# Expert weights loaded in quarters of a matrix instead of halves

## The edit

Each half is loaded by two transfers of 1 MB, with a semaphore for each quarter, and TensorE waits for a quarter at every second `k`. When a slot may be refilled is unchanged: by halves.

```diff
     def load_half(sp, j, e, h):
 
         s = j % 5
-        sp.dma_start(slots[s][:, 4 * h:4 * h + 4],
-                     i["w_" + KINDS[j % 3]][0, bass.ds(e, 1), 512 * h:512 * h + 512].rearrange("o (p t) n -> p (o t) n", t=4)
-                     ).then_inc(S[f"slot{s}{h}_in"], 16)
+        rows = i["w_" + KINDS[j % 3]][0, bass.ds(e, 1), 512 * h:512 * h + 512].rearrange("o (p t) n -> p (o t) n", t=4)
+        for q in range(2):
+            k = 4 * h + 2 * q
+            sp.dma_start(slots[s][:, k:k + 2], rows[:, 2 * q:2 * q + 2]).then_inc(S[f"slot{s}{k // 2}_in"], 16)
...
                 for k in range(KT):
-                    if k % 4 == 0:
-                        pe.wait_ge(S[f"slot{j % 5}{k // 4}_in"], (before + (j // 5 + 1)) * 16)
+                    if k % 2 == 0:
+                        pe.wait_ge(S[f"slot{j % 5}{k // 2}_in"], (before + (j // 5 + 1)) * 16)
```

## The program it belongs to

```python
def expert(args):
    xi, e = args
    gate = jnp.minimum(xi @ w_gate[e] + b_gate[e], SWIGLU_LIMIT)
    up = jnp.clip(xi @ w_up[e] + b_up[e], -SWIGLU_LIMIT, SWIGLU_LIMIT)
    return ((up + 1.0) * gate * jax.nn.sigmoid(SWIGLU_ALPHA * gate)) @ w_down[e] + b_down[e]
```

## Baseline

| | us |
|---|---|
| median of 3 runs | 1436.66 (1430.33 to 1439.42) |
| profiled execution, its own time | 1436.94 |
| its span | 1435.3 |
| TensorE matmuls busy | 1338.5 (93% of the span) |
| VectorE busy | 536.4 (37%) |
| ScalarE busy | 179.4 (13%) |

### Profiler output for the unedited kernel

How to read it: one execution, slowest core, us unless ns; L and a number is a source line. 1 busy time by engine, 2 the same in 40 slices (tenths; PEclk the granted TensorE clock), 3 DMA queues, 4 the chain that set the end, 5 groups by cost and what they waited for, 6 DMA issues and landing times.

```text
span 1435.3 us, 17319 instructions
## 1 busy us (share of the span) xinstructions
PE 1338.5 (93%) x6552; PEld 630.3 (44%) x6552; DVE 536.4 (37%) x1148; ACT 179.4 (13%) x404; POOL 85.9 (6%) x124
## 2 busy tenths in 40 slices
PE   7999999978889799999999999999999899998997
PEld 6774788965465533333333333333333233332332
DVE  3523986646622522322332332233223232232323
ACT  2333213114300100000000000000000000000000
POOL 0000003311200000000000000000000000000000
PEclk9998997996899689999999999999999999999999
DMA  7522983022898579999999999999999999999996
GB/s 231 204 82 81 361 298 119 32 60 69 252 335 381 205 293 422 426 426 426 427 428 427 426 427 428 427 428 428 427 427 427 428 428 428 426 427 427 428 428 258
DMA packets 73104, 484.59 MB, mean 338 GB/s; under 512 B 11987, under 2 KB 16603, under 8 KB 48352
## 3 DMA queue, kind: packets, MB, share of 16 engines
q1 hardware_dynamic: 57828, 450.77, 76.3%
q10 hardware_dynamic: 10356, 21.17, 4.1%
q0 software_dynamic: 4880, 12.11, 2.5%
HBM read 482.09 MB, written 5.92 MB: 340 GB/s over the span
## 4 chain that ended last, share of the span: by engine, by line
PE 38%; DMA 25%; DVE 3%; issue 0%; ACT 0%; DVEq 0%; ACTq 0%
PE bank L1835 30%; DMA wgx<-in_w_up 6%; DMA wux<-in_w_up 6%; DMA wd<-in_w_up 6%; DMA wg<-in_w_up 3%; DMA wu<-in_w_up 3%; PE bank L1845 2%; PE bank L1825 2%; PE bank L1902 1%; DVE sg L2005 1%; DVE sg L2002 1%; PE bank L1816 1%; PE bank L1878 1%; PE bank L1851 1%; PE bank L1861 0%; DVE xr L1962 0%
## 5 line engine op out<-in xcount | busy, mean ns | idle before, releaser
L505 PE MATMUL bank<-hT,wg 128*128 128x280 f32 x640 | 158.0, 407 | 1.1 <-DVE hT L634 1.1
L1962 DVE TENSOR_TENSOR xr<-xr,bank 128x512 f32<-128x512 f32 (+1 forms) x198 | 126.2, 677 | 40.3 <-PE bank L1845 36.6
L505 PEld LDWEIGHTS bank<-hT,wg 128*128 128x128 f32 x640 | 123.3, 194 | 32.5 <-issue 1.4
L1845 PE MATMUL bank<-sg,comb 64*128 64x512 f32 (+1 forms) x384 | 105.3, 626 | 0.8 <-ACT sg L1933 0.8
L1988 DVE COPY xT<-bank 128x512 f32<-128x512 f32 x32 | 22.1, 691 | 218.4 <-PE bank L1878 217.4
L1835 PE MATMUL bank<-wg,xT 128*64 128x512 f32 x416 | 94.6, 606 | 5.7 <-DMA wg<-in_w_up 5.7
L1835 PE MATMUL bank<-wgx,xT 128*64 128x512 f32 x416 | 92.8, 596 | 5.9 <-DMA wgx<-in_w_up 5.9
L1835 PE MATMUL bank<-wu,xT 128*64 128x512 f32 x416 | 92.8, 596 | 5.1 <-DMA wu<-in_w_up 5.1
L1835 PE MATMUL bank<-wux,xT 128*64 128x512 f32 x416 | 92.8, 596 | 5.0 <-DMA wux<-in_w_up 4.9
L1994 DVE TENSOR_SCALAR sg<-bank 128x512 f32<-128x512 f32 x32 | 22.1, 691 | 187.2 <-PE bank L1835 187.2
L2002 DVE TENSOR_SCALAR sg<-bank 128x512 f32<-128x512 f32 x32 | 22.1, 691 | 184.8 <-PE bank L1835 184.8
(11 more groups left out here) (435 smaller groups left out, 1574.3 us busy)
## 6 DMA issues: line engine op xcount, KB each, us to landing
wu<-in_w_up SPq DMA_DIRECT2D x14, 2048.0 KB, 36.6
wux<-in_w_up SPq DMA_DIRECT2D x14, 2048.0 KB, 39.9
wg<-in_w_gate SPq DMA_DIRECT2D x14, 2048.0 KB, 36.7
wgx<-in_w_gate SPq DMA_DIRECT2D x14, 2048.0 KB, 38.8
wd<-in_w_down SPq DMA_DIRECT2D x14, 2048.0 KB, 37.2
wg<-in_w_down SPq DMA_DIRECT2D x14, 2048.0 KB, 39.5
wu<-in_w_gate SPq DMA_DIRECT2D x12, 2048.0 KB, 35.9
wd<-in_w_up SPq DMA_DIRECT2D x12, 2048.0 KB, 35.8
```

Source lines behind the costliest of these rows:

```text
L505: last = mm(ps(b, P, T), w[:, k, P * c:P * c + P], hT[:, k], start=k == 0, stop=k == 7)
L1845: last = mm(bank[banks[a]][0:COUNT[t], :], comb[q, P * t:P * t + COUNT[t]], ysb[q, :], start=True, stop=True)
L1962: last = tt(xr[0:n, t, c], xr[0:n, t, c], bank[banks[a]][0:n, :], ALU.add)
```

## On the chip

Run time went up by 0.81%.

With quarters the kernel took 1443.52 us (median of 8 runs, 1439.6 to 1454.54) against 1432.25 us (8 runs, 1426.51 to 1439.42) for the kernel before: ratio 1.0081, 95% interval 1.0056 to 1.0106, or 11.3 us slower (8 to 15 us). The profiled execution took 1439.6 us, its span is 1437.8 us.

The account below looks back on a forecast made before the run. The prediction took the DMA engines, saturated among the experts, as the bound. It added 11 us for extra packets to 1436.7 us and took off 1.8 us at the tail, giving 1446 us, range 1433 to 1456 us.

Parts of the forecast that it names:

- That DMA is the bound among the experts: Mixture of experts, 560 to 1420 us: DMA engines busy all the time, share 1.00 to 1.01, moving 426 to 427 GB/s.
- The price of a contiguous run: Expert weight loads: each packet added by 8 KB instead of 16 KB runs costs 9.5 ns per engine, 1.5% in all.
- The discount: Expert weight loads: 15 us of added packet cost counted as 11, the 4 KB stretch being short and differently laid out.
- The time over which the price is paid: Expert weight loads: the packet cost was applied over 984 us, from 436 to 1420 us, giving 15 us.
- the term: Expert weight loads: the cost of the added packets, counted as 11 us in the forecast sum.
- The tail: After the last "up" piece lands: 8 matmuls left instead of 16 before the activation, 1.84 us gained, once.
- The sum: Whole kernel: 1436.7 + 11 - 1.8 = 1446 us.
- its base: Whole kernel before the change: 1436.7 us, the time to which the forecast added its terms.
- The strongest way to the other side: Expert weight loads: 8 KB packets cost no more per byte than 16 KB; only the tail is left, 1435 us.

## Afterwards

### Why the prediction was right

The main cause of the 11.3 us is the length of the contiguous runs, not the number of transfers. A quarter gives each partition 8 KB where a half gave 16 KB. With 8 KB runs, and still one transfer and one semaphore per half, the DMA rate fell from 427 to 421 GB/s just as with the change (84.16 and 84.14 MB in the same 200 us, 85.44 before), and the kernel was 0.93% slower (0.61 to 1.24%). From the first refill of a slot to the last landing of "up" that kernel took 914.4 us, as the change did, against 900.5 before. Whether the 9.3 ns for each added piece are spent in the engine or at the memory behind it, no experiment here tells.

Point by point:

- That DMA is the bound among the experts: right. Its engines are busy throughout at share 1.01, before and after, and the stage grew by the fall of the rate, 900.5 to 914.4 us (1.5%, as the bytes moved in 200 us fell from 85.44 to 84.14 MB). TensorE waited for DMA in both kernels, 25.8 us in all before and 27.6 us after.
- The price of a contiguous run, 9.5 ns, worked out from a stretch of only 14 us in the kernel before, where other matrices of the layer, `w_o` and the end of `p_f` among them, were loaded in 4 KB runs at 408 GB/s: right. The experts' weights loaded in 4 KB runs moved at 409 GB/s, so the price holds for this layout too. The discount that the prediction then took for the short stretch and the other layout, from 15 to 11 us, was not needed.
- The time over which the price is paid: too long. The prediction let the queue run full from 436 us on, 984 us in all. In fact it ran empty several times between 455 and 512 us: SyncE waited 31.0 us for TensorE to be done with `w_o`, which still held a slot, and 19.2 us for the first expert to use up half a slot. The price is paid from the first refill on, 900 us, which gives 13.9 us where 15 was worked out. This error of 1 us upward and the discount of 4 us downward left the term at 11 us, 2.9 too small.
- The tail: right. 8 matmuls instead of 16 were forecast to save 1.84 us; the way from the last landing of "up" to the end shrank by 1.7 us. Before that, quarters shorten single waits of TensorE for DMA (none is longer than 0.6 us, against 1.3 us before), but the next piece comes when DMA brings it: the waits together did not shrink (25.8 us before, 27.6 us after).
- The sum: 13.9 - 1.7 = 12.2 us by the traces, 11.3 us by the medians, 9 us net in the forecast. That the forecast of 1446 us lies within 3 us of the measured 1443.5 is in part luck: its net loss was 2 to 3 us too small, and its base, 1436.7 us from three runs, lay 4.4 us above the 1432.3 us of eight.

The strongest way to the other side, that 8 KB costs no more per byte than 16 KB, is refuted by the rate alone.

Nor did the smaller transfer as such cost anything. The Trainium skill, "DMA: Bandwidth & Descriptors", section "Measured (HBM→SBUF, 128 partitions, SWDGE, issued from GpSimd)", advises batches of at least 1 MiB and lists 341 GB/s for a 1 MB transfer against 425 for 16 MB. Here, with many transfers queued from SyncE, 1 MB and 2 MB moved the same 421 GB/s once the runs were alike.

### What to carry to other kernels

Where DMA is saturated, a finer transfer is worth only what it takes off the last wait of the stage, and it costs what it does to the contiguous runs: look at bytes per partition, not at the size of the transfer or the number of semaphores. The price can be read before anything is built, from two saturated stretches of the same trace with different run lengths. Over all 128 partitions a piece of 1 MB has no more than 8 KB for each, so here smaller pieces and long runs exclude each other; cutting the partitions in two kept the runs at 16 KB and moved 215 GB/s. Quarters for the last half of the last "up" alone would, by these numbers, keep the 1.7 us and pay for almost no shorter run; no experiment here tried it.

### What the runs showed that was not expected

With each half of a matrix loaded by two transfers of 64 partitions, DMA moved 215 to 216 GB/s (from 700 to 1700 us) instead of 427, with its engines shown as busy all the time, and the kernel took 2304.5 us: the busy share does not tell whether the engines carry what they can. While TensorE was busy 615 of 1000 us there, its granted clock was 0.81 of 2.4 GHz, an average over its two levels, 2.4 and 1.2 GHz; the other kernels show 1.00 among the experts, with TensorE busy 378 to 392 of 400 us from 560 us on.

With shorter runs SyncE spends its time issuing rather than waiting. The page of the kernel after shows it in the chain that ended last, by engine:

```profile
SPq 43%; PE 18%; DMA 2%; issue 2%; DVE 1%; ACT 0%; DVEq 0%; ACTq 0%
```

SyncE's timeline of the same kernel (start us, us, what) shows the issues:

```profile
1147.00 12.20 SPq L1504 DMA_DIRECT2D wu<-in_w_down  x4
1159.43 7.77 SPq L1504 DMA_DIRECT2D wd<-in_w_gate  x4
```

Four issues take 8 to 12 us, about the time of the 4 MB that they ask for (4.19 MB at 421 GB/s is 10 us), and SyncE's wait for TensorE fell from 788 to 179 us. The chain puts 43% on issuing, yet it is not the bound: at the first refill of a slot, with the queue empty, the same four issues took 4.24 us, and with 8 KB runs and half as many issues the chain put 42% on issuing and the rate was the same 421 GB/s. It looks like a full queue that holds SyncE back, though what fills it was not isolated.
